# A routed expert stage that computes only each row's two experts, with the expert weights copied to bf16 rows in DRAM during the first attention

**Trace summary.** How to read it: one execution, slowest core, us unless ns; L and a number is a source line. 1 busy time by engine, 2 the same in 40 slices (tenths; PEclk the granted TensorE clock), 3 DMA queues, 4 the chain that set the end, 5 groups by cost and what they waited for, 6 DMA issues and landing times.

```text
span 6454.0 us, 86238 instructions; the slowest of 8 cores (6363.1 to 6454.0 us)
## 1 busy us (share of the span) xinstructions
PE 4899.2 (76%) x29885; PEld 2691.3 (42%) x30257; DVE 2675.1 (41%) x4602; ACT 1907.7 (30%) x3779; POOL 422.3 (7%) x452
## 2 busy tenths in 40 slices
PE   5676767676767676759995453559999999999998
PEld 2343434343434343434443232234444444444444
DVE  2555455545555555422224655223333333333232
ACT  5434343434343434322014554121101101011011
POOL 0000000000000000001010000001101111110010
PEclk7777677767676767679997666769999999998788
DMA  3321212121212121043333110303333333333323
GB/s 117 35 35 21 36 21 36 23 34 22 35 21 36 22 35 23 18 107 35 30 35 74 17 19 18 94 7 35 36 33 37 35 38 35 32 35 32 32 28 73
DMA packets 630754, 239.79 MB, mean 37 GB/s; under 512 B 563088, under 2 KB 619152, under 8 KB 629696
## 3 DMA queue, kind: packets, MB, share of 16 engines
q0 software_dynamic: 553984, 140.01, 22.7%
q1 hardware_dynamic: 76352, 94.24, 4.6%
HBM read 325.46 MB, written 48.71 MB: 58 GB/s over the span
## 4 chain that ended last, share of the span: by engine, by line
PE 61%; DVE 14%; ACT 11%; issue 8%; DMA 3%; another core or an unknown queue 2%; DVEq 0%; ACTq 0%; SPq 0%; POOL 0%; POOLq 0%
PE t_ps L1162 25%; PE t_ps L1174 12%; PE t_ps L576 6%; PE t_ps L553 5%; DVE a_qz_u L771 3%; ACT a_et_u L676 2%; ACT a_sd_u L649 2%; PE t_ps L956 2%; ACT a_sd_u L651 1%; PE t_ps L594 1%; DVE a_qd_u L702 1%; DVE a_prod_u L713 1%; DVE a_acc_u L830 1%; PE t_ps L595 1%
## 5 line engine op out<-in xcount | busy, mean ns | idle before, releaser
L1162 PE MATMUL t_ps<-f_h_u,f_wgu_u 128*128 128x512 bf16 (+2 forms) x8630 | 1638.3, 349 | 17.2 <-ACT f_sd_u L203 4.3
L1162 PEld LDWEIGHTS t_ps<-f_h_u,f_wgu_u 128*128 128x128 bf16 x8800 | 764.2, 99 | 891.5 <-issue 213.2
L553 PE MATMUL t_ps<-t_R,a_w_u 128*128 128x512 bf16 (+2 forms) x2574 | 683.9, 423 | 312.0 <-DVE a_qz_u L771 237.6
L1174 PE MATMUL t_ps<-f_a_u,f_wd_u 128*128 128x512 bf16 (+2 forms) x4320 | 814.1, 346 | 57.0 <-DVE t_R L1235 54.6
L1197 ACT ACTIVATE f_sg_u<-t_ps 128x512 f32<-128x512 f32 (+2 forms) x550 | 285.2, 519 | 1439.9 <-PE t_ps L1162 1438.0
L1221 DVE TENSOR_TENSOR f_sg_u<-f_sg_u,t_ps 128x512 f32<-128x512 f32 (+1 forms) x440 | 256.2, 582 | 858.6 <-PE t_ps L1162 858.6
L1174 PEld LDWEIGHTS t_ps<-f_a_u,f_wd_u 128*128 128x128 bf16 x4400 | 383.9, 99 | 486.4 <-issue 133.7
L553 PEld LDWEIGHTS t_ps<-t_R,a_w_u 128*128 128x128 bf16 x2640 | 274.7, 113 | 716.2 <-issue 571.3
L771 DVE SCALAR_TENSOR_TENSOR a_qz_u<-t_ps,t_pvec,a_sd_u 64x512 bf16<-64x512 f32 (+1 forms) x320 | 447.9, 1400 | 250.3 <-ACT a_sd_u L651 243.4
L1235 DVE TENSOR_TENSOR t_R<-t_R,t_ps 128x512 f32<-128x512 f32 (+2 forms) x400 | 229.9, 588 | 633.1 <-PE t_ps L1174 604.9
L676 ACT ACTIVATE a_et_u<-t_ps 128x512 bf16<-128x512 f32 x520 | 307.3, 596 | 537.0 <-PE t_ps L595 534.9
(11 more groups left out here) (144 smaller groups left out, 4802.9 us busy)
## 6 DMA issues: line engine op xcount, KB each, us to landing
f_wgu_u<-w_gu_moe POOLq DMA_DIRECT2D x176, 256.0 KB, 4.9
f_wd_u<-w_down_moe POOLq DMA_DIRECT2D x64, 352.0 KB, 5.5
a_w_u<-w_in_a POOLq DMA_DIRECT2D x72, 256.0 KB, 7.7
p_xr_u<-xin SPq DMA_DIRECT2D x33, 512.0 KB, 7.5
a_kc_u<-ca POOLq DMA_DIRECT2D x24, 512.0 KB, 9.1
a_vc_u<-ca POOLq DMA_DIRECT2D x24, 512.0 KB, 6.8
kvp<-a_vf_u SPq DMA_DIRECT2D x176, 64.0 KB, 1.7
f_wgu_u<-w_gu_dense POOLq DMA_DIRECT2D x44, 256.0 KB, 5.0
```

The costliest lines, as they stand in the source:

```text
L553: i = e.e.matmul(bq4[x % 4][:, 0:n], lhsT=w[:, s, j, k, :], rhs=hsrc[:, k, col0 + c0:col0 + c0 + n], start=(k == 0), stop=(k == KC - 1))
L1162: i = e.e.matmul(p.PS[u % 2 * 2 + h][:, 0:n], lhsT=wgu[:, jj % 2, h, k, :], rhs=hT[:, k, c0:c0 + n], start=(k == 0), stop=(k == KC - 1))
L1174: i = e.e.matmul(p.PS[4 + y % 2][:, 0:n], lhsT=wd[:, nd % 2, j, :], rhs=aT[:, j, c0:c0 + n], start=(j == 0), stop=(j == 10))
```

**Old kernel.**

| what | us | from |
|---|---|---|
| profiled execution, span | 6454.0 | page |
| cores 0 to 3, cores 4 to 7, median span | 6415.6, 6373.1 | spans by core |
| PE busy, whole span | 4899.2 (76%) | page |
| PE busy in 300 to 2900 us (first attention) | 1760.5, clock 0.71 | busy time by stretch |
| PE busy in 5000 to 5500 us (routed stage) | 478.8, clock 0.98 | busy time by stretch |
| first expert matmul, first transpose of the output stage | 4320.6, 6417.1 | chain of waits |
| DMA share, 300 to 2900, 5000 to 5500 us | 0.23, 0.35 | busy time by stretch |

**Computes.**

```python
D_MODEL = 1024; N_EXPERTS = 8; TOP_K = 2; D_FF_EXPERT = 1408

def swiglu(h, w_gu, w_down):
    g, u = jnp.split(h @ w_gu, 2, axis=-1)
    return (jax.nn.silu(g) * u) @ w_down

def moe_swiglu(h, w_router, w_gu, w_down):
    N, T, D = h.shape
    hf = h.reshape(N * T, D)
    logits = jnp.einsum('md,de->me', hf, w_router, preferred_element_type=jnp.float32)
    top_logit, top_idx = lax.top_k(logits, TOP_K)
    top_gate = jax.nn.softmax(top_logit, axis=-1)
    gate = jnp.sum(jax.nn.one_hot(top_idx, N_EXPERTS, dtype=jnp.float32) * top_gate[..., None], axis=1)
    y = jnp.zeros_like(hf)
    for e in range(N_EXPERTS):
        y = y + gate[:, e:e + 1].astype(hf.dtype) * swiglu(hf, w_gu[e], w_down[e])
    return y.reshape(N, T, D)

# the layer's end: xp = xp + moe_swiglu(rms_norm(xp, norm_ffn_moe), w_router, w_gu_moe, w_down_moe)
```

**Change tried.** The host now hands over the expert weights in another order of rows: for gate and up 128 rows of 2048 values for each expert and hidden block, for down 128 rows of 5632 values for each expert and half of the outputs. During the first attention, after the weight loads of each of the 24 groups, five DMAs copy them in DRAM from fp32 to bf16, 104 copies in all. The routed stage is split in two. stage_route norms, finds the logits, stores the residual rows to the output and the normed rows in bf16 to DRAM, and computes for each core a table of 24 tiles of 256 places: each expert has as many tiles as its rows need, empty places have gate zero and scatter to rows behind the output that nobody reads. stage_experts fetches for each tile the rows and the weights of that tile's expert by index, multiplies, scales by the gate on eviction, and adds the rows to the output in DRAM with an accumulating DMA by index. The weights are fetched anew for each tile. stage_output is gone, and with it the additions into the residual on the chip.

```diff
@@ declare
+    p.w_gu_m = p.din("w_gu_moe", [8 * 11 * 128, 2048])
+    p.w_dn_m = p.din("w_down_moe", [8 * 2 * 128, 5632])
+    p.wgu_b = nc.dram_tensor("t_wgu_b", [8 * 11 * 128, 2048], BF16).ap()
+    p.wd_b = nc.dram_tensor("t_wd_b", [8 * 2 * 128, 5632], BF16).ap()
+    p.h_rows = nc.dram_tensor("t_h_rows", [NROW, D], BF16).ap()
...
@@ stage_attention, pool
                     if isA:
                         for j in range(3):
                             e.e.dma_start(out=w[:, s, j], in_=view(G.g * 3072 + G.hp * 128 + 1024 * j)).then_inc(*w_in_slot[s][j].landed(*G.key))
+                        issue_casts(p, e, 5)
                     else:
...
@@ stage_ffn
-def stage_ffn(p, layer):
-
-    isMoe = layer == 1
-    clo = 128 if isMoe else 0
-    tiles = ctiles(clo, NC)
-    nexp = 8 if isMoe else 2
+def stage_ffn(p):
+
+    tiles = ctiles(0, NC)
...
-                        pu, s = p.PS[u % 2 * 2 + 1][:, 0:n], sg[:, u % 2, 0:n]
-                        if isMoe:
-                            e.e.tensor_tensor(out=s, in0=s, in1=pu, op=ALU.mult).then_inc(*multiplied.at(u))
-                            e.wait_ge(multiplied, u)
-                            e.wait_ge(g_act, ex, t)
-                            e.e.tensor_tensor(out=aT[:, j, c0:c0 + n], in0=s, in1=gb[:, c0:c0 + n], op=ALU.mult).then_inc(*made.at(jj, t))
-                        else:
-                            e.e.tensor_tensor(out=aT[:, j, c0:c0 + n], in0=s, in1=pu, op=ALU.mult).then_inc(*made.at(jj, t))
+                        e.e.tensor_tensor(out=aT[:, j, c0:c0 + n], in0=sg[:, u % 2, 0:n], in1=p.PS[u % 2 * 2 + 1][:, 0:n], op=ALU.mult).then_inc(*made.at(jj, t))
...
-def stage_output(p):
...
+def issue_casts(p, e, n):
+
+    for c in range(p.cast_next[0], min(p.cast_next[0] + n, 8 * 13)):
+        ex, i = divmod(c, 13)
+        if i < 11:
+            r0 = (ex * 11 + i) * 128
+            e.e.dma_start(out=p.wgu_b[r0:r0 + 128, :], in_=p.w_gu_m[r0:r0 + 128, :]).then_inc(*p.cast_done.landed())
+        else:
+            r0 = (ex * 2 + i - 11) * 128
+            e.e.dma_start(out=p.wd_b[r0:r0 + 128, :].rearrange("p (a x) -> (p a) x", a=4),
+                          in_=p.w_dn_m[r0:r0 + 128, :].rearrange("p (a x) -> (p a) x", a=4)).then_inc(*p.cast_done.landed())
+        p.cast_next[0] = c + 1
+
+def stage_route(p):
...
+        def sp(e):
+            e.e.dma_start(out=wr[:], in_=p.w_rt.rearrange("(k p) e -> p k e", p=128)).then_inc(*wr_in.landed())
+            for s, (t, t0, n) in enumerate(subs):
+                e.wait_ge(x_copied, 2 * s + 1)
+                e.e.dma_start(out=p.y[128 * s:128 * s + n, :], in_=xrow[0:n, s % 2, :]).then_inc(*x_out[s % 2].landed(s))
+                e.wait_ge(h_copied, s)
+                e.e.dma_start(out=p.h_rows[128 * s:128 * s + n, :], in_=hrow[0:n, s % 2, :]).then_inc(*h_out[s % 2].landed(s))
 
...
+                    for half in range(2):
+                        if s:
+                            e.wait_ge(x_copied, 2 * (s - 1) + half)
+                        for kk in range(4):
+                            i = e.e.transpose(p.PS[half][0:tn, kk * 128:(kk + 1) * 128], p.xT[:, half * 4 + kk, c0 + t0:c0 + t0 + tn], p.ident)
+                        i.then_inc(*x_turned.at(2 * s + half))
...
+                        i = e.e.transpose(hp_[0:tn, k * 128:(k + 1) * 128], hb[:, k, t0:t0 + tn], p.identb)
+                    i.then_inc(*h_turned.at(s))
+            e.wait_ge(d, "chosen")
+            e.e.matmul(PC[:, 0:144], lhsT=p.upper, rhs=chosen[:].rearrange("p s e -> p (s e)"), start=True, stop=False)
+            for s in range(17):
+                i = e.e.matmul(PC[:, 8 * (s + 1):144], lhsT=p.onesb, rhs=chosen[:, s, :].unsqueeze(1).to_broadcast([128, 17 - s, 8]),
+                               start=False, stop=(s == 16))
+            i.then_inc(*placed.at())
+            for i_ in range(34):
+                e.wait_ge(a_made, i_)
+                e.wait_ge(b_made, i_)
+                e.e.matmul(PT[:, 0:96], lhsT=am[:, i_ % 4, :], rhs=bm[:, i_ % 4, :], start=(i_ == 0), stop=(i_ == 33)).then_inc(*slotted.at(i_))
...
+                for s, (ts, t0, tn) in enumerate(subs):
+                    if ts != t:
+                        continue
+                    for half in range(2):
+                        if s >= 2 and half == 0:
+                            e.wait_ge(x_out[s % 2], s - 2)
+                        e.wait_ge(x_turned, 2 * s + half)
+                        e.e.activation(out=xrow[0:tn, s % 2, half * 512:(half + 1) * 512], in_=p.PS[half][0:tn, :], func=AF.Copy).then_inc(*x_copied.at(2 * s + half))
...
+                e.e.tensor_copy(out=hb[:, :, 0:n], in_=hf[:, :, 0:n]).then_inc(*hcast.at(t))
...
+                    e.e.tensor_copy(out=hrow[0:tn, s % 2, :], in_=p.PS[4 + s % 2][0:tn, :].bitcast(BF16)).then_inc(*h_copied.at(s))
...
+            for i_ in range(34):
+                c, s = divmod(i_, 17)
+                if i_ >= 4:
+                    e.wait_ge(slotted, i_ - 4)
+                e.e.tensor_scalar(out=am[:, i_ % 4, :], in0=cst[:, C_IO:C_IO + 128], scalar1=lo[:, c, s:s + 1], scalar2=None, op0=ALU.is_equal).then_inc(*a_made.at(i_))
+                e.e.scalar_tensor_tensor(out=bm[:, i_ % 4, :].rearrange("p (v x) -> p v x", v=2),
+                                         in0=cst[:, C_IO:C_IO + 48].unsqueeze(1).to_broadcast([128, 2, 48]), scalar=hi[:, c, s:s + 1],
+                                         in1=vals[:, c, s, :].unsqueeze(2).to_broadcast([128, 2, 48]), op0=ALU.is_equal, op1=ALU.mult).then_inc(*b_made.at(i_))
+            e.wait_ge(slotted, 33)
...
+def stage_experts(p):
+
+    NTL = 24
+    with ExitStack() as st:
+        gu = p.sbuf(st, "e_gu", [128, 2, 11, 2048], BF16)
+        wd = [p.sbuf(st, "e_wd", [128, 2, 5632], BF16), p.R1[:, 47104:69632].bitcast(BF16).rearrange("p (h c) -> p h c", h=2)]
+        hrow = p.R1[:, 0:8192].bitcast(BF16).rearrange("p (b i c) -> p b i c", b=2, i=2)
+        hT = p.R1[:, 8192:16384].bitcast(BF16).rearrange("p (b k c) -> p b k c", b=2, k=KC)
+        aT = p.R1[:, 16384:27648].bitcast(BF16).rearrange("p (b j c) -> p b j c", b=2, j=11)
+        sg = p.R1[:, 27648:30720].bitcast(F32).rearrange("p (b c) -> p b c", b=3)
+        o = p.R1[:, 30720:47104].bitcast(F32).rearrange("p (b i c) -> p b i c", b=2, i=2)
...
+        def load_gu(e, k, j):
+            if k >= 2:
+                e.wait_ge(multiplied, k - 2, j)
+            e.e.indirect_dma_start(out=gu[:, k % 2, j, :], out_offset=None, in_=p.wgu_b[:, :],
+                                   in_offset=bass.IndirectOffsetOnAxis(ap=p.gu_idx[:, k:k + 1], axis=0),
+                                   element_offset=j * 128 * 2048).then_inc(*gu_in[k % 2][j].landed(k))
+
+        def load_wd(e, k, half):
+            if k >= 2:
+                e.wait_ge(downed, k - 2, half, 1)
+            e.e.indirect_dma_start(out=wd[k % 2][:, half, :], out_offset=None, in_=p.wd_b[:, :],
+                                   in_offset=bass.IndirectOffsetOnAxis(ap=p.wd_idx[:, k:k + 1], axis=0),
+                                   element_offset=half * 128 * 5632).then_inc(*wd_in[k % 2][half].landed(k))
+
+        def load_h(e, k):
+            for i in range(2):
+                if k >= 2:
+                    e.wait_ge(turned, k - 2, 1)
+                e.e.indirect_dma_start(out=hrow[:, k % 2, i, :], out_offset=None, in_=p.h_rows[:, :],
+                                       in_offset=bass.IndirectOffsetOnAxis(ap=p.g_idx[:, 2 * k + i:2 * k + i + 1], axis=0)).then_inc(*h_in[k % 2][i].landed(k))
+
+        def put_rows(e, k, i):
+            e.wait_ge(scaled, k, 1, i)
+            if k or i:
+                e.wait_ge(put, *((k, 0) if i else (k - 1, 1)))
+            e.e.indirect_dma_start(out=p.y[:, :], out_offset=bass.IndirectOffsetOnAxis(ap=p.s_idx[:, 2 * k + i:2 * k + i + 1], axis=0),
+                                   in_=o[:, k % 2, i, :], in_offset=None, bounds_check=NY - 1,
+                                   compute_op=ALU.add).then_inc(*put.landed(k, i))
+
+        def pool(e):
+            e.wait_ge(p.cast_done)
+            load_h(e, 0)
+            for j in range(11):
+                load_gu(e, 0, j)
+            for half in range(2):
+                load_wd(e, 0, half)
+            load_h(e, 1)
+            for j in range(11):
+                load_gu(e, 1, j)
+            for half in range(2):
+                load_wd(e, 1, half)
+            for k in range(NTL):
+                if k >= 1 and k + 1 < NTL:
+                    load_wd(e, k + 1, 1)
+                for j in range(11):
+                    if k + 2 < NTL:
+                        load_gu(e, k + 2, j)
+                    if k and j == 2:
+                        put_rows(e, k - 1, 0)
+                    if k and j == 5:
+                        put_rows(e, k - 1, 1)
+                if k + 2 < NTL:
+                    load_h(e, k + 2)
+                    load_wd(e, k + 2, 0)
+            put_rows(e, NTL - 1, 0)
```

(187 more changed lines are left out.)

291 lines of the change are left out of this document (175 added, 116 removed).

**Outcome.** New time over old: 0.822, so faster.

The seven runs of the new kernel lie between 5232.2 and 5408.0 us, their median is 5346.72 us. In three of the seven a die ran at a lower clock and in a fourth (5389.7 us) cores 0 and 1 ended 150 to 185 us after the others at an unchanged clock; the remaining three took 5232.2, 5246.2 and 5262.3 us, and against the like runs of the kernel before the ratio is 0.822, with a 95% interval of 0.8198 to 0.8242. That is 1136 us less, 5247 us.

What follows compares the result with a forecast made beforehand. The routed stage before was taken as PE-bound, the new one as fetch-bound: 6383 - 2097 - 37 + 888 + 30 + 20 + 60 = 5247 us. Predicted 5250 us, 8 times in 10 between 5080 and 5560 us.

Steps and rivals of the forecast that it cites:

- The fetch of weights and rows sets the pace: Expert stage: fetching 10.2 MB a tile, no longer PE, sets the pace, at 37 us a tile, 888 us for 24 tiles.
- the first fetches and the last scatter: Start and end of the expert stage: 20 us added to the kernel.
- a little more: Adding scatter in each tile: its read half lifts the 34 us for the bytes slightly, to 37 us a tile.
- PE gets gaps and a lower clock: Expert stage: PE has gaps and its clock may fall, which would give a similar pace.
- POOL's 17 indirect DMAs a tile hide: Expert stage, POOL: 17 indirect DMAs a tile at 0.88 us each take 15 us and hide.
- the 5 us each: Rival, POOL: 408 indirect DMAs at about 5 us take 2040 us, kernel 6400 us; slower by over 2% had chance 0.02.
- The 104 copies of the weights to bf16 during the first attention: First attention: 464 us of DMA time mostly hides; 60 us charged for weights and caches queued behind the copies.
- The route stage with its transposes, row stores and tables: Before the expert stage: transposes, row stores and the chain that builds the tables add 30 us.
- The expert matmuls and the output stage that go: End of the kernel before: 2097 us of PE-bound routed matmuls and 37 us of output stage are removed.

**Why the prediction was right.**

The main cause of the gain is that PE multiplies only the rows that chose an expert: (176 x 256 + 44 x 512) x 24 = 1.62 million matmul columns a core in place of 264 x 2064 x 8 = 4.36 million. From the first expert matmul to the end core 6 took 2050.5 us before and 899.1 us after, which is the whole gain of 1152 us on that core. PE's time follows the columns: the expert matmuls before lasted 2013 us, 1.62 / 4.36 of that is 749 us, and 742 to 747 us were measured for the whole stage on cores 0 to 3 when the weights were fetched for two tiles only, so that PE set the pace. What holds the stage at 899 us is the fetch and no longer PE: with the weight fetches of 22 of the 24 tiles left out it fell from 902 to 746 us on core 2 and from 899 to 779 us on core 6, with PE 98% busy at a clock of 1.00, and a tile from 36.3 and 36.5 to 30.2 us; with half of the gate and up matmuls left out instead the stage stayed at 878 and 901 us, and a tile at 36.2 and 36.7 us.

Point by point:

- **The fetch of weights and rows sets the pace, 37 us a tile, 888 us, and 20 us for the first fetches and the last scatter.** Right in cause and size: 908 forecast, 899 measured, 36.5 us a tile on core 6 and 36.3 on core 2. The DMA engines are 0.97 to 0.98 busy at 289 GB/s; the estimate came from 298 GB/s of the input rows. The Trainium skill, "HBM Reference", Specifications (TRN2), puts a core's share of the memory at about 358 GB/s when both cores of a pair stream. In the middle of the stage the traces stay below that, 287 to 291 GB/s with the adding scatters and 315 GB/s on the same core without the addition. For some 20 us of the first fetches core 6 of the kernel that fetches weights for two tiles only went above it, at 381 to 437 GB/s; whether its neighbour streamed at that moment is not shown.
- **The read half of the addition costs "a little more".** It was a real term, 3.5 us a tile and 84 us in all on core 6 (61 us on core 2), shown by the same scatter without the addition. 34 us for the bytes and 3.5 us more make 37.5; 36.3 and 36.5 were measured.
- **PE gets gaps and a lower clock.** It is 88% busy at a clock of 0.93, and 98% busy at 1.00 (2.4 GHz) once the fetches are gone. This costs nothing here, since PE waits anyway: cores 0 and 1, at a clock of 0.81, needed 36.2 to 36.4 us a tile too.
- **POOL's 17 indirect DMAs a tile hide.** Right. They cost 0.94 us, the scatters 1.61 us, 17.3 us of a 36 us tile, and not the 5 us each with which the kernel would have ended at 6400 us.
- **The 104 copies of the weights to bf16 during the first attention, 60 us.** Too dear. As a mean of the cores the first dense matmul came 3 to 6 us later than before in four kernels with all 104 copies, and 9 to 12 us later than with 13 of them; by the end of the second output projection these four were 4 to 6 us late, core 6 of the changed kernel 20 us. The median landing of the attention's weight blocks did rise from 7.7 to 17.1 us behind the copies, but little of that reached the time; that they are fetched far enough ahead is argued from the code.
- **The route stage with its transposes, row stores and tables, 30 us more than the norm and gates before.** Wrong in sign. From the end of the output projection to the first expert matmul core 6 took 163.7 us in place of 184.6 (162.6 to 179.4 us on the eight cores, 184.0 to 184.6 before). Before, each of the 16 groups of 128 rows ran through its own chain of gate steps and came 6.4 us after the one before; now they follow every 3 to 6 us although each is also transposed twice, the gates are found once for all 17 groups, and the four gate broadcasts of 2.9 us are gone. This is read from the two traces; no run tested it.
- **The expert matmuls and the output stage that go, 2097 + 37 us.** Mis-sized by 83 us. It was read from the slowest core of an execution of 6454.0 us, whose clock in the stage was down to 0.80 for a while, and subtracted from a median of 6383.09 us. On core 6 the two together are 2050.5 us, on cores 2 to 5 and 7 the same within 1 us.

So the mechanism was right, but that the time came within 3 us (5250 forecast, 5247 measured) is luck; it is nearer than its terms. On core 6 the removed stage was 83 us too large, and against it stood 9 us too much for the experts, 51 for the route stage and 40 for the copies, so that a forecast difference of 1136 us met a measured one of 1152 us.

**What to carry to other kernels.**

When a change replaces arithmetic by repeated fetches, price the tile twice, once for PE and once for the DMA engines, and take the larger; here they were 30 and 36 us, so fewer matmuls would bring nothing more, and fewer bytes or no addition at most the 6 us between them. A wait that the profile names behind a full DMA queue is not a place to repair: moving the rows to the front of the queue moved the wait, gained under 2% of the stage and left the pace as it was. Compare the pace of the tiles and not only the length of the stage, whose first tile varied by tens of us. Take the length of a removed stage from a core with the same clock as in the time from which it is subtracted.

**What the runs showed of the hardware.**

- A scatter that adds costs DMA time well beyond its bytes. With the weight fetches gone, row gathers and adding scatters moved 26.2 MB in 500 us and kept the queue's share at 31.0%, 155 us, that is 169 GB/s, two thirds of the bytes being the scatters'; the whole traffic, mostly weights, with plain scatters ran at 157.12 MB in 94.6% of 500 us, 332 GB/s. With all fetches kept, the addition alone made 84 us on core 6, 1.75 us for each of 48 scatters of 0.52 MB. The page's count of bytes read from HBM did not show it: 545.36 MB with the addition, without it, and with no scatter at all. The Trainium skill, "DMA: Bandwidth & Descriptors", Rules for kernel authors, says that an accumulating DMA reads its destination and writes it later; the time agrees with that, the counter does not show it.
- TensorE's clock followed how PE was fed: 1.00 with PE 98% busy, 0.90 to 0.95 with it waiting for rows in every tile, 0.71 to 0.84 with 40% of the matmuls gone (a 256-column matmul took 305 ns in place of 273 on core 2). The last figure is from an execution that had a lower clock on all cores already before the stage, so how much of it came from the gaps is not separated. On cores 0 and 1 of the changed kernel's profiled execution it stayed at 0.81 with PE 98 to 99% busy, and the tile was 36.2 us there too, now set by PE: the two bounds nearly coincide. The Trainium skill, "TensorE: Matmul & The Clock Gate", Seeing it yourself, tells of a current limit that takes a whole die to 13/16 of the clock under dense matmuls. The 0.81 agrees, the whole die does not: cores 2 and 3 had 0.95 and 0.96 in the same stretch, with PE 88 to 89% busy. With the weights fetched for two tiles only, all eight cores ran PE 98% busy for 600 us at 1.00, where that limit would be expected; here the measurement decides. That the limit was at work on cores 0 and 1 is not shown by any run.
- Pairs of cores sometimes took longer in the expert stage without a lower clock ahead of it: 973 and 996 us for cores 6 and 7 with the rows gathered first, 991 and 961 us for cores 4 and 5 of the changed kernel, 1047 and 1053 us for cores 0 and 1 with the plain scatter, at DMA shares of 0.75 to 0.99, 0.84 to 0.92 and 0.63 to 0.77. On the last two PE waited more and the tile took 42.5 us in place of 33.0. The six cores of the kernel before that had the higher clock had no such spread, 2050 to 2051 us each. It may reach the measured time: in one of the seven executions of the changed kernel (5389.7 us) cores 0 and 1 ended 150 to 185 us after the others at an unchanged clock. What held these cores back was not tried and stays open.
